# The last second-gate tile moved behind the expert rows of a decoder layer

## What was changed

One of the eight gate2 tiles, the last, is no longer read with the others but after all units, in two halves of 1 MB, into the place of unit 29. Its product goes to PSUM bank 5, on top of the sum of the other seven, which VectorE has copied into `res` and which TensorE puts into the bank by products with the identity. TensorE then multiplies the late tile, and the result is formed as (late sum) * (normed and scaled y2) + x1. The last five units are gathered whole, as the others. TensorE takes the other gate2 tiles in the order 1, 4, 0, 5, 2, 6, 3; the places are numbered in that order. The product of `gam` moves behind unit 0's v product, and VectorE makes the indices of the shared units before the dot product of unit 0.

```diff
-G2_W = [_i for _i in range(KD // 2) if _i not in G2_RING]
+G2_LATE = KD // 2 - 1
+G2_W = [_i for _i in range(KD // 2) if _i not in (*G2_RING, G2_LATE)]
...
-PLACES = [*(RING_ROWS + n % RING for n in G2_AT), *((END["gate2"] - WRING + i) % WRING for i in range(4)), RING_ROWS + 3]
-SPLIT = len(UNITS) - LAST
+_ring, _w = [RING_ROWS + n % RING for n in G2_AT], [(END["gate2"] - WRING + i) % WRING for i in range(4)]
+PLACES = [_w[0], _w[1], _ring[0], _w[2], _ring[1], RING_ROWS + 3, _w[3], _ring[2]]
...
+        def late(b):
+            return rows[:, PLACES[len(UNITS) % ROWS], b * D:(b + 1) * D]
...
                 if n >= ROWS:
                     pool.wait_ge(v_mm, n - ROWS + 1)
-                elif n < G2_RINGS:
-                    pool.wait_ge(gate_used, n + 1)
-                elif n < G2_RINGS + 3:
-                    pool.wait_ge(w_used, END["gate2"] - WRING + n - G2_RINGS + 1)
-                elif n == ROWS - 2:
-                    pool.wait_ge(g2_mm, 1)
+                elif n in (0, 1, 3, 6):
+                    pool.wait_ge(w_used, END["gate2"] - WRING + 1 + (0, 1, 3, 6).index(n))
+                elif n in (2, 4, 7):
+                    pool.wait_ge(gate_used, 1 + (2, 4, 7).index(n))
                 else:
                     pool.wait_ge(idx_ok, 2)
...
-            for n in range(SPLIT):
-                kind, i = UNITS[n]
+            for n, (kind, i) in enumerate(UNITS):
...
-            pool.wait_ge(idxs_ok, 1)
-            halves = args["experts"].rearrange("e (s d) -> (e s) d", s=2)
-            for part in range(2):
-                for n in range(SPLIT, len(UNITS)):
-                    place_free(n)
-                    gather(halves, idx_s[:, part, n - SPLIT:n - SPLIT + 1], v_row(n) if part else u_row(n),
-                           v_full[n - SPLIT] if part else row_full[n % ROWS], 2 * EXPERTS - 1)
+
+            place_free(len(UNITS))
+            for b in range(2):
+                pool.dma_start(late(b), args["w_gate2"][G2_LATE][:, b * D:(b + 1) * D]).then_inc(late_full[b], 16)
...
-            def gate2(lo, hi):
-
-                for i in range(lo, hi):
+            def gate2(*tiles):
+
+                for i in tiles:
...
-            gate2(0, 2)
+            gate2(1, 4, 0)
...
-            gate2(2, 3)
+            gate2(5)
...
-                if g in (2, 4):
-                    gate2(g // 2 + 2, g // 2 + 3)
-            gate2(5, 6)
+                if g == 2:
+                    gate2(2)
+                if g == 5:
+                    gate2(6)
+            gate2(3)
...
-            gate2(6, 7)
...
-            gate2(7, KD // 2)
...
+            def gam_products():
+
+                pe.wait_ge(gw_ok, 2)
+                for s in range(MULTI):
+                    for k in range(ROW):
+                        last = mm(ps[:, 5, 3 * s * OWN:3 * (s + 1) * OWN], place(k, s), gam_p[:, k, :, :].rearrange("p q t -> p (q t)"),
+                                  start=k == 0, stop=k == ROW - 1)
+                last.then_inc(gam_mm, 1)
...
-                ahead = range(n + AHEAD, n + AHEAD + 1) if n < SPLIT else range(n + AHEAD, len(UNITS)) if n == SPLIT else ()
-                for later in ahead:
+                for later in range(n + AHEAD, min(n + AHEAD + 1, len(UNITS))):
...
+                if n == 0:
+                    gam_products()
+                if n == len(UNITS) - 2:
+
+                    pe.wait_ge(g2_ok, 1)
+                    pe.wait_ge(tr_ev, CC * MULTI)
+                    for j in range(HS):
+                        mm(ps[block_rows(j), 5, :], ident[:, j * OWN:(j + 1) * OWN], res[:, :], start=True, stop=False)
+            for b in range(2):
+                pe.wait_ge(late_full[b], 16)
+                for j in range(HS):
+                    last = mm(ps[block_rows(j), 5, :], csb[:, 2 * G2_LATE + b, :], late(b)[:, j * CB:(j + 1) * CB],
+                              start=False, stop=b == 1)
+                if b == 0:
+                    token_sum(S_F, P, f_ss, f_sq, f_mm)
+            last.then_inc(late_mm, 1)
...
-            own_dots(0)
             dve.wait_ge(cnt_mm, 3)
             link(copy(idx_mf, ps[:, 0, 0:3 * MULTI].rearrange("p (s v) -> p s v", s=MULTI)))
             ts(empty, idx_mf[:, :, 2], 0.0, OUTSIDE, ALU.is_equal, ALU.mult)
             link(stt(idx_mf[:, :, 0], idx_mf[:, :, 0], float(NK), idx_mf[:, :, 1], ALU.mult, ALU.add))
             tt(idx_m[:, 0:MULTI], idx_mf[:, :, 0], empty, ALU.add).then_inc(idxm_ok, 1)
+            own_dots(0)
...
-            dve.wait_ge(g2_mm, 1)
-            dve.wait_ge(wide_ev, 3)
-            tt(gg2[:, :], ps[:, 7, :], gg2[:, :], ALU.mult).then_inc(g2_ok, 1)
+            dve.wait_ge(gate_used, G2_RINGS)
+            copy(res[:, :], ps[:, 7, :]).then_inc(g2_ok, 1)
...
-            dve.wait_ge(g2_ok, 1)
             dve.wait_ge(f_sq, 1)
-            tt(gg2[:, :], ps[:, 0, :], gg2[:, :], ALU.mult)
+            dve.wait_ge(wide_ev, 3)
             inverse(f_r, f_root)
+            link(stt(gg2[:, :], ps[:, 0, :], f_r, gg2[:, :], ALU.mult, ALU.mult))
+            dve.wait_ge(late_mm, 1)
             for b in range(2):
                 half = slice(b * (CB // 2), (b + 1) * (CB // 2))
-                stt(res[:, half], gg2[:, half], f_r, x1[:, half], ALU.mult, ALU.add).then_inc(f_out, 1)
+                link(tt(res[:, half], ps[:, 5, half], gg2[:, half], ALU.mult))
+                tt(res[:, half], res[:, half], x1[:, half], ALU.add).then_inc(f_out, 1)
```

More of the change, by code:

```diff
@@ L45 @@
 ROWS = 8
-LAST = 5
 RING_ROWS = WRING
@@ L238, in build @@
     off = at("off", z + 8032, [P, OWN])
-    idx_s = at("idx_s", z + 3904, [P, 2, LAST], U32)
-    idx_d = at("idx_d", z + 3968, [P, LAST])
     z = 165888
@@ L333, in build @@
         row_full = [sem(f"row_full{q}") for q in range(ROWS)]
-        v_full = [sem(f"v_full{q}") for q in range(LAST)]
+        late_full = [sem(f"late_full{q}") for q in range(2)]
         w_used, ada_used, ones_ok, c_exp, c_ok = map(sem, ("w_used", "ada_used", "ones_ok", "c_exp", "c_ok"))
@@ L352, in build @@
             "pq_ev", "pqt_mm", "pqt_ev", "key_ev", "r_peak", "r_exp", "idx_ok"))
-        g2_mm, g2_ok, pq_used = sem("g2_mm"), sem("g2_ok"), sem("pq_used")
+        late_mm, g2_ok, pq_used = sem("late_mm"), sem("g2_ok"), sem("pq_used")
         zero_ok, bc_mm, u_dot, mix_ok, v_mm = map(sem, ("zero_ok", "bc_mm", "u_dot", "mix_ok", "v_mm"))
@@ L359, in build @@
         idxm_ok, gate_ok, gw_ok, gam_mm, gam_ok = map(sem, ("idxm_ok", "gate_ok", "gw_ok", "gam_mm", "gam_ok"))
-        place_ok, idxs_ok = sem("place_ok"), sem("idxs_ok")
+        place_ok = sem("place_ok")
         own_ok, own_sum, level_ok, level_sum = map(sem, ("own_ok", "own_sum", "level_ok", "level_sum"))
@@ L765, in gate2 @@
                             c0 = (k % 2) * D + j * CB
-                            last = mm(ps[block_rows(j), 7, :], csb[:, k, :], w[:, c0:c0 + CB], start=False, stop=k == KD - 1)
-                    last.then_inc(gate_used if i in G2_RING else g2_mm if i == KD // 2 - 1 else w_used, 1)
+                            last = mm(ps[block_rows(j), 7, :], csb[:, k, :], w[:, c0:c0 + CB], start=False, stop=k == 2 * G2_RING[-1] + 1)
+                    last.then_inc(gate_used if i in G2_RING else w_used, 1)
             pe.wait_ge(csb_ok, 1)
             repeated(7, R_GATE2, stop=False)
-            gate2(0, 2)
+            gate2(1, 4, 0)
             pe.wait_ge(tabs_ok, 1)
@@ L889, in _ @@
                     first_half(n + 1)
[L890 to L893, removed]
+                pe.wait_ge(row_full[n % ROWS], 16 * (n // ROWS + 1))
                 if kind == "own":
@@ L902, in _ @@
                 last.then_inc(v_mm, 1)
-            token_sum(S_F, P, f_ss, f_sq, f_mm)
+                if n == 0:
[13 more added lines that the diff above has]
+            last.then_inc(late_mm, 1)
         @block.scalar
@@ L1339, in _ @@
             dve.wait_ge(idx_ok, 2)
[L1340 to L1343, removed]
             link(ts(rest_a, slot[:, :], 0.0, None, ALU.is_equal))
```

## The program it belongs to

```python
mod = (silu(c) @ w_ada[l] + b_ada[l]).reshape(B, 6, 1, D_MODEL)   # D_MODEL = 2048
shift1, scale1, gate1, shift2, scale2, gate2 = (mod[:, i] for i in range(6))
...
h2 = rmsnorm(x, g_pre_ffn[l]) * (1.0 + scale2) + shift2
# peer: 8 heads x 16 experts for each of the 256 tokens, out of 128*128 experts
a  = gelu(einsum('cd,ckd->ck', h2, u_tab[ids])) * g      # u row of each expert
y2 = einsum('ck,ckd->cd', a, v_tab[ids])                 # v row of each expert
x  = x + gate2 * rmsnorm(y2, g_post_ffn[l])
```

## Baseline

| | before |
|---|---|
| median of 3 runs | 725.56 us |
| the profiled execution's own time | 725.38 us |
| its span, slowest core (all cores) | 723.6 us (718.2 to 723.6 us) |
| mean granted TensorE clock of the cores | 0.775 to 0.788 |
| TensorE busy | 480.3 us, 66% |
| VectorE busy | 348.5 us, 48% |
| ScalarE busy | 87.5 us, 12% |
| GpSimd busy | 65.4 us, 9% |
| moved by DMA | 241.94 MB, mean 334 GB/s |
| share of DMA in the chain that ended last | 65% |

### Its profile

The page is one execution under the profiler, slowest core; times in us unless marked ns, Lnnn a source line. Parts: engine busy times, 40 slices in busy tenths (PEclk is TensorE's granted clock), DMA queues, the critical chain, the costliest instruction groups (busy, mean ns, idle before and its releaser), DMA issues.

```text
span 723.6 us, 6049 instructions; the slowest of 8 cores (718.2 to 723.6 us)
## 1 busy us (share of the span) xinstructions
PE 480.3 (66%) x2437; PEld 222.6 (31%) x2437; DVE 348.5 (48%) x552; ACT 87.5 (12%) x197; POOL 65.4 (9%) x90
## 2 busy tenths in 40 slices
PE   0519639999996755766437676555448786667785
PEld 0417427777732222222114311101122322122211
DVE  0864468555653360672613740202955962434473
ACT  2101010101020000001103100201010132122212
POOL 1000000000000000010000000000012132212230
PEclk9858758887888888888667889766676898778886
DMA  8999999999999999999999999999999999999994
GB/s 265 339 336 340 345 343 346 341 344 342 343 342 339 343 343 342 343 343 330 346 344 339 348 344 345 346 351 342 343 335 332 328 330 342 343 342 347 345 324 148
DMA packets 21065, 241.94 MB, mean 334 GB/s; under 512 B 3971, under 2 KB 4739, under 8 KB 4867
## 3 DMA queue, kind: packets, MB, share of 16 engines
q0 software_dynamic: 12384, 150.19, 60.0%
q1 hardware_dynamic: 7776, 90.75, 37.6%
q10 hardware_dynamic: 878, 0.63, 0.3%
HBM read 260.59 MB, written 0.26 MB: 360 GB/s over the span
## 4 chain that ended last, share of the span: by engine, by line
DMA 65%; PE 26%; DVE 6%; issue 2%; ACT 1%; POOL 0%; DVEq 0%; POOLq 0%
DMA wring<-w_p 14%; DMA ring<-w_ada 12%; DMA wring<-w_out 8%; DMA rows<-experts,idx 7%; PE ps L511 7%; DMA wring<-w_pq 6%; DMA ring<-w_gate 6%; DMA wring<-w_uk 6%; PE ps L524 4%; PE ps L506 4%; DMA rows<-experts,idx_m 4%; DVE rows L1386 2%; DMA rows<-experts,idx_s 2%; PE ps L900 2%; PE ps L694 2%; DVE acc L1089 2%
## 5 line engine op out<-in xcount | busy, mean ns | idle before, releaser
L1089 DVE SCALAR_TENSOR_TENSOR acc<-ring,small,acc 128x1024 f32<-128x1024 f32 (+1 forms) x105 | 182.7, 1740 | 84.7 <-DMA ring<-w_ada 81.4
L524 PE MATMUL ps<-wring,hT 128*128 128x512 f32 x128 | 77.6, 763 | 42.8 <-DMA wring<-w_p 42.1
L1386 DVE SCALAR_TENSOR_TENSOR rows<-rows,ps 128x1024 f32<-128x1024 f32 x64 | 75.1, 1217 | 28.6 <-DMA rows<-experts,idx 27.0
L511 PE MATMUL ps<-hT,wring 128*128 128x256 f32 x256 | 68.4, 427 | 0.0
L821 PE MATMUL ps<-hbw,sel 96*128 96x512 bf16 x128 | 44.6, 445 | 25.4 <-DVE rows L1386 24.4
L511 PEld LDWEIGHTS ps<-hT,wring 128*128 128x128 f32 x256 | 53.1, 213 | 15.3 <-issue 7.3
L524 PEld LDWEIGHTS ps<-wring,hT 128*128 128x128 f32 x128 | 29.5, 242 | 90.5 <-DMA wring<-w_p 52.6
L419 POOL DMA_DIRECT2D ring<-w_ada x40 | 21.3, 535 | 338.3 <-DVE acc L1089 337.5
L506 PE MATMUL ps<-hT,wring 128*128 128x256 f32 x128 | 38.8, 457 | 11.8 <-ACT hT L942 11.8
L900 PE MATMUL ps<-rows,mixw 128*32 128x512 f32 x256 | 43.2, 782 | 1.5 <-DMA rows<-experts,idx_s 1.5
L433 POOL DMA_INDIRECT rows<-experts,idx x27 | 26.9, 996 | 126.7 <-PE ps L900 69.5
(11 more groups left out here) (303 smaller groups left out, 434.8 us busy)
## 6 DMA issues: line engine op xcount, KB each, us to landing
ring<-w_ada POOLq DMA_DIRECT2D x40, 2048.0 KB, 32.0
wring<-w_p SPq DMA_DIRECT2D x16, 1408.0 KB, 29.8
wring<-w_out SPq DMA_DIRECT2D x8, 2048.0 KB, 21.9
wring<-w_pq SPq DMA_DIRECT2D x7, 2048.0 KB, 22.4
wring<-w_p SPq DMA_DIRECT2D x8, 1600.0 KB, 27.9
wring<-w_gate SPq DMA_DIRECT2D x5, 2048.0 KB, 27.6
ring<-w_gate POOLq DMA_DIRECT2D x3, 2048.0 KB, 29.4
wring<-w_uq SPq DMA_DIRECT2D x3, 1536.0 KB, 35.1
```

Source lines behind the costliest of these rows:

```text
L511: last = mm(ps[:, 3 + b // 2, (b % 2) * T:(b % 2 + 1) * T], w[:, c0:c0 + P], hT[:, k, 0:T], start=k == 0 and b % 2 == 0, stop=k == KD - 1, ...
L524: mm(ps[:, n, :], hT[:, k, t * P:(t + 1) * P], w_tile(m)[:, c * 512:(c + 1) * 512], start=k == 0, stop=k == KD - 1)
L1089: ins = stt(a, src, cs[:, k:k + 1], a, ALU.mult, ALU.add)
L1386: stt(half, half, 1.0, flat(ps[:, 1 + 2 * hf:3 + 2 * hf, :]), ALU.mult, ALU.mult, accum_out=dots[:, i, hf:hf + 1]).then_inc(u_dot, 1)
```

## Measured

The kernel needs nearly the same time, 0.41% more.

The changed kernel took 729.33 us (median of 12 runs, 727.12 to 732.03) against 726.30 us for the kernel before in the same sets (12 runs, 724.03 to 730.85). The ratio is 1.0041, 95% interval 1.0023 to 1.0059, so about 3.0 us are lost. The forecast was 722.8 us, with 726.2 us as its upper bound.

The account below looks back on a forecast made before the run. DMA engines were taken to bound the kernel from the first gate2 tile to the last expert row; gains of 0.9 (end), 0.8 (halved gathers) and 1.05 (start of gathers), 2.75 us off 725.56, gave 722.8 us, range 718.8 to 726.2.

Parts of the forecast that it names:

- four gathers can be issued in its stead: Start of the gathers: the removed tile takes 6 us of queued work away, but four gathers can replace it; no loss counted.
- the end: After the last byte: products, two multiplications, two additions and the store take 5.6 us instead of 6.5, a gain of 0.9 us.
- the last row's own chain: At the end: the last row's work takes 7.5 us, about tying with the late tile's 6.1 us transfer plus 1.6 us products.
- the halved gathers: Over 700 to 710 us: dropping half-row gathers, at 315 GB/s against 343 elsewhere, gains about 0.8 us.
- the order of landing: Start of the gathers: tiles taken as they land, and one fewer, bring indices and places earlier; 1.05 us gained.
- the dip that the forecast named: DMA share falling to 0.75 in 549 to 552 us because row gathers came late; closing it gains 0.75 us.
- The slower way that the forecast named: Last unit's rows land only with the late tile: 11.5 us end instead of 6.5, about 728.7 us; slower by over 0.3%, chance 0.10.

## Afterwards

### Why the prediction was wrong

**The main cause.** The removed gate2 tile was what kept the DMA engines busy until the first row gather could be issued. In the median core the first indices release that gather at 536.1 us before and at 536.5 us with the change; with 2 MB less queued the engines ran dry, at a DMA share of 0.46, 0.10 and 0.72 in three successive stretches of 3 us from 534 us on in the slowest core. There 14 us at 0.62 cost 5.3 us; in the median core the loss is 3.3 us, against 0.1 before. That is as much as the whole loss: from the first gate2 issue to the end of the core the median core needs 226.3 us instead of 222.9, and of these 3.4 us hardly anything stands behind the last landing (6.1 us against 5.9). The experiments bear it out. A kernel that read this tile with the other gate2 tiles again and kept the halved units lost nothing at the gathers. Leaving the tile out of that kernel brought the gap back (4.8 us in the median core) and made it just 1.3 us faster (ratios 0.9965 against 0.9982), though 2 MB take 6.1 us at 343 GB/s.

**The step that failed: "four gathers can be issued in its stead".** They can, but not soon enough. The forecast saw the 6 us of queued work go and did not set the first gather's issue beside the moment at which the remaining gate2 bytes end. The first was in the trace before: the first gather was issued at 536.0 us, behind a queue that the tile helped to fill. The term was put at nothing and measured 5.0 us in the slowest core (5.3 us lost against 0.3), 3.2 us in the median core. The Trainium skill, "DMA: Bandwidth & Descriptors", section "Anatomy of one DMA — SWDGE (gpsimd) path", says that DMA engines never wait on semaphores themselves; the wait is in the issuing sequencer, and the engines consume what is queued. The trace agrees: while GpSimd waited 36.39 us for the indices, the queue drained, and the share fell to 0.10.

**A term that was mis-sized: the end.** The forecast counted what stands behind the last byte, 5.6 us against 6.5, a gain of 0.9 us. It was 5.9 us in the slowest core and 6.1 in the median core. Before, it was 6.5 us in the slowest core, but 5.9 in six of the other seven, so in the median core nothing was gained. That the last row's own chain would just tie with the late tile was right. The row landed at 715.88 us and gave its scaled result 6.9 us later (7.5 forecast), at 722.8; the tile landed 4.9 us behind the row, at 720.8 us, and its last products ended at 722.4. Counted from the last row, the work behind it did grow by 4.3 us, from 6.5 to 10.8 us, and only a tile that lands well behind the row can hide this. About 3.3 us of it come from whole units: the dot products, gelu and weight of a whole row follow its landing, where halved units had them done. With the tile read early as before, whole units in place of halved ones took the work behind the last landing from 5.9 to 9.3 us and the kernel 0.65% or 4.8 us up (ratio 1.0047 against 0.9982). About 1.6 us more come from the last steps: the scaled result is multiplied by gate2, which is complete only with the late tile, and then x1 is added. (The two sum to 4.9 and not 4.3 us, since the slowest core before had 6.5 us where most had 5.9.) Moving the tile behind the rows hides this chain: not reading the late tile at all gave 1.0030 against 1.0056, 1.9 us with overlapping intervals. So the late tile repays the price of whole units and no more, and the gap is lost on top.

**A step that was right and could not show: the halved gathers.** Whole units do run faster. On the second chip, with the tile early in both, the median core moved 345 GB/s over 700 to 710 us with whole units and 333 with halves. In the changed kernel the slowest core moved 344 GB/s there, against 315 before, but part of these bytes are the late tile's. The 0.8 us counted for it were not measured by themselves.

**A step that was right and small: the order of landing.** Lookups did finish earlier. The fifth gather, the first that waits for all lookups, was issued at 548.33 us instead of 553.42, and the dip that the forecast named was gone (share 1.02 over 549 to 552 us, 0.75 before). Alone, the new order of tiles and indices (tile early, halves kept) made the kernel 0.2% faster, ratio 0.9982 with an interval of 0.9955 to 1.0008, so it cannot be told from nothing; 1.05 us had been counted.

**Sum.** The changed kernel took 3.0 us more (ratio 1.0041 on one chip, 1.0056 on another), and the spans of the two slowest cores differ by 3.1: the last byte landed 3.7 us later, at 720.8 instead of 717.13 us, and 0.6 us less followed it. Since 5.0 us more were lost in the gap, the other changes may have gained about 1.3 us in the transfers, where 1.85 had been counted; that is an estimate. The slower way that the forecast named (the last row landing only together with the late tile, 728.7 us) has nearly the time, 729.33 us, and nearly the length behind the row, 11.5 us against 10.8. But the row landed 4.9 us ahead of the tile and not with it; both were late because of the gap ahead of all rows. That its time came close is luck.

What stays open: a run of the changed kernel with the tile read both early and late came out 5.8 us slower by its times and 2.5 us by its profile, with a wide interval. So the gap as the cause rests on the tile left out and on the balance of the traces, not on a filled gap. A kernel with the late tile and halved units was not run.

### What to carry to other kernels

In a kernel that is bound by transfers, ask of each transfer not how long it is but what the engines would do without it: work that is queued ahead of a data-dependent gather is a buffer, and its size must reach to the gather's issue. Read the issue time of the first dependent transfer and the time at which the independent bytes end; if the second would come first, the move makes a gap. When a trick at the end (here halved rows) is dropped for another (here a late tile), price the new end against the old trick, from the landing that sets the end to the last store, and read that length in all cores: the slowest one's 6.5 us was 5.9 in most others.

### What the runs showed of the hardware

The same kernel took 726.30 us on one chip and 736.90 to 737.99 us on another, with single runs there from 733.33 to 741.06 us; only ratios within one set could be compared, and their intervals were up to 1.6% wide.

The engines do not start at once when gathers are issued: with gathers issued at 537.86 and 539.16 us the share over 537 to 540 us was 0.10, and the next 3 us still had only 0.72.

The last bytes come in on few engines. In the kernel before, slowest core, the DMA share was 0.42 over 712 to 714 us and 0.09 over 714 to 716 us, yet the last half row landed only at 717.13 us.
